# Recurrent block: VectorE's order of work within a head

## The edit

In VectorE's list, `masked(s - 1)` and `states(s - 1)` now stand ahead of `differences(s)`, and `inner_keys(s)` stands ahead of `gated(s - 1)` and of the last split. No instruction is added or taken away, and the other engines' lists are the same.

```diff
             for s in range(HG):
                 split(4 * s + 3)
-                differences(s)
-                split(4 * s + 4)
                 if s >= 1:
                     masked(s - 1)
                     states(s - 1)
+                differences(s)
+                split(4 * s + 4)
                 split(4 * s + 5)
+                inner_keys(s)
                 if s >= 1:
                     gated(s - 1)
                 split(4 * s + 6)
-                inner_keys(s)
```

## What the kernel has to compute

```python
def step(S, inp):
    qc, kc, vc, gc = inp
    b = jnp.cumsum(gc, axis=-2)
    diff = b[..., :, None, :] - b[..., None, :, :]
    decay = jnp.exp(jnp.where(mask[:, :, None], diff, -jnp.inf))
    attn = jnp.einsum('bhtsk,bhsk->bhts', decay * qc[..., :, None, :], kc)
    o = jnp.einsum('bhts,bhsv->bhtv', attn, vc) + jnp.einsum('bhtk,bhkv->bhtv', qc * jnp.exp(b), S)
    b_last = b[..., -1:, :]
    S = jnp.exp(b_last[..., 0, :])[..., None] * S + jnp.einsum('bhsk,bhsv->bhkv', kc * jnp.exp(b_last - b), vc)
    return S, o
...
h = x @ w_in
q, f, i, g = jnp.split(h, [HGRN_F_DIM, 2 * HGRN_F_DIM, 2 * HGRN_F_DIM + D_MODEL], axis=-1)
q = jax.nn.silu(q.astype(jnp.float32))
fg = lb + (1.0 - lb) * jax.nn.sigmoid(f.astype(jnp.float32))
k = 1.0 - fg
logf = jnp.log(fg)
...
o = rms_norm_2(o, g_norm) * jax.nn.silu(g.astype(jnp.float32).reshape(B, T, HGRN_HEADS, HGRN_V_DIM))
return o.reshape(B, T, D_MODEL).astype(dt) @ w_o
```

## The kernel as it stood

| what | before |
|---|---|
| device time, median of 3 (lowest to highest) | 1865.22 us (1864.23 to 1865.68) |
| the profiled execution, its time | 1865.66 us |
| its span in the profile | 1863.9 us |
| mean granted TensorE clock | 0.986 |
| TensorE busy, whole span | 1783.9 us (96%) |
| VectorE busy | 924.6 us (50%) |
| ScalarE busy | 796.6 us (43%) |
| TensorE idle before the inner product (L3134), until VectorE's inner keys (L3351) | 4.1 us, once |
| first and last matmul of the inner product (L3134) | 1215.7 us, 1414.6 us |

### Its profile

The page is one execution under the profiler, slowest core; times in us unless marked ns, Lnnn a source line. Parts: engine busy times, 40 slices in busy tenths (PEclk is TensorE's granted clock), DMA queues, the critical chain, the costliest instruction groups (busy, mean ns, idle before and its releaser), DMA issues. The chain is left out here.

```text
span 1863.9 us, 31746 instructions
## 1 busy us (share of the span) xinstructions
PE 1783.9 (96%) x12692; PEld 1399.7 (75%) x12692; DVE 924.6 (50%) x1686; ACT 796.6 (43%) x1376; POOL 238.1 (13%) x199
## 2 busy tenths in 40 slices
PE   6999999899999999999999999999998999999996
PEld 5676666576775666778888888778887788888885
DVE  4673554545558795363333333664555643333333
ACT  4543444355443545463232332765654443232222
POOL 2011223000125000030000000322311110000000
PEclk9999999899999999999999999989999999999998
DMA  5231101200112000222333333222220233333331
GB/s 191 90 97 62 36 25 36 86 24 13 46 64 57 29 31 12 69 91 90 98 93 101 90 102 92 84 80 69 70 79 24 91 96 95 101 90 101 92 100 46
DMA packets 40218, 137.18 MB, mean 74 GB/s; under 512 B 5088, under 2 KB 5536, under 8 KB 39840
## 3 DMA queue, kind: packets, MB, share of 16 engines
q1 hardware_dynamic: 39232, 133.22, 23.2%
q10 hardware_dynamic: 864, 2.23, 0.3%
HBM read 132.55 MB, written 2.10 MB: 72 GB/s over the span
## 5 line engine op out<-in xcount | busy, mean ns | idle before, releaser
L150 DVE TENSOR_TENSOR big_parts<-ring,big_parts 128x1024 fp32r<-128x1024 f32 x181 | 226.2, 1253 | 515.4 <-ACT big_parts L145 514.0
L176 PE MATMUL bank<-h_parts,big_parts 128*128 128x512 f32 (+1 forms) x1024 | 403.1, 394 | 5.4 <-DVE big_parts L150 4.6
L177 PE MATMUL bank<-y_parts,big_parts 128*128 128x512 f32 (+1 forms) x1024 | 398.7, 389 | 0.0
L178 PE MATMUL bank<-h_parts,big_parts 128*128 128x512 f32 (+1 forms) x1024 | 398.5, 389 | 0.0
L145 ACT ACTIVATE big_parts<-ring 128x1024 fp32r<-128x1024 f32 x181 | 191.1, 1059 | 362.6 <-PE bank L178 361.2
L176 PEld LDWEIGHTS bank<-h_parts,big_parts 128*128 128x128 f32 x1024 | 193.1, 189 | 46.6 <-DVE big_parts L150 5.0
L178 PEld LDWEIGHTS bank<-h_parts,big_parts 128*128 128x128 f32 x1024 | 192.9, 188 | 40.0
L177 PEld LDWEIGHTS bank<-y_parts,big_parts 128*128 128x128 f32 x1024 | 193.1, 189 | 37.6
L177 PE MATMUL bank<-work_parts,big_parts 128*128 128x512 f32 x384 | 149.6, 389 | 0.0
L176 PE MATMUL bank<-big_parts 128*128 128x512 f32 x352 | 137.3, 390 | 0.0
L178 PE MATMUL bank<-big_parts 128*128 128x512 f32 x352 | 137.1, 389 | 0.0
(11 more groups left out here) (434 smaller groups left out, 2861.0 us busy)
## 6 DMA issues: line engine op xcount, KB each, us to landing
ring<-in_wstream SPq DMA_DIRECT2D x229, 512.0 KB, 3.6
x<-in_xt SPq DMA_DIRECT2D x8, 512.0 KB, 7.0
out_t<-x SPq DMA_DIRECT2D x8, 256.0 KB, 2.0
work<-in_memt ACTq DMA_DIRECT2D x1, 1024.0 KB, 7.8
y<-in_cw SPq DMA_DIRECT2D x1, 1024.0 KB, 5.1
cst<-in_cst ACTq DMA_DIRECT2D x1, 768.0 KB, 8.2
cos<-in_wstream SPq DMA_DIRECT2D x3, 256.0 KB, 2.5
sin<-in_wstream SPq DMA_DIRECT2D x3, 256.0 KB, 4.3
```

What stands on the lines that cost most here:

```text
L150: dve.tensor_tensor(self.place(n)[:, 1, :, :], self.ring[:, n % RING, :, :], self.place(n)[:, 0, :, :].bitcast(F32), ALU.subtract).then_in ...
L176: pe.matmul(out, w[0], x[0], start=start, stop=False, skip_group_check=True)
L177: pe.matmul(out, w[0], x[1], start=False, stop=False, skip_group_check=True)
L178: return pe.matmul(out, w[1], x[0], start=False, stop=stop, skip_group_check=True)
```

## Measured

The kernel now needs 1.3% more time.

| what | before | changed |
|---|---|---|
| device time, median of 4 (lowest to highest) | 1864.72 us (1863.12 to 1865.68) | 1890.63 us (1889.01 to 1892.38) |
| ratio to before, 95% interval | | 1.013 [1.0116, 1.0144] |
| the profiled execution, its span | 1863.9 us | 1890.6 us |
| mean granted TensorE clock | 0.986 | 0.983 |

What follows compares the result with a forecast made beforehand. TensorE was taken to bound the recurrent block, repeating every 29.16 us per head. From 1865.2 us, plus 22.4 for waits in seven heads, minus 3.7 in the first head, came 1883.9; predicted 1884 us, range 1876 to 1893.

Steps and rivals of the forecast that it cites:

- the lower clock: Waits in every head could lower TensorE's granted clock and cost some microseconds more; not counted in the sum.
- The chain: From the state update's end, states through ScalarE's squares take 13.4 us, so squares end at 1323.9 instead of 1319.6.
- the wait: TensorE, at the sums of squares in mid fourth projection, waits 3.0 us for squares, 3.2 with hand-overs between engines.
- Seven waits: TensorE's wait before the sums of squares happens in seven heads, adding about 22 us (22.4 in the sum).
- Gain in the first head: Inner keys moved ahead should be ready, giving back 3.7 us of TensorE's 4.1 us wait for them.
- Later heads, inner keys early in either order: After the first head, inner keys are ready before the inner product in both orders; no gain counted there.
- the case that the states cost nothing: ScalarE's slack keeps squares ahead of TensorE's sums; only the first head's gain remains, about 1861.5 us; faster by over 0.2%: 0.04.

## Looking back

### Why the prediction was right, and where its terms missed

The forecast was 1884 us (range 1876 to 1893) against 1890.6 measured: the direction and the main mechanism were right, and two costs, the lower clock and the end of the block, were left out of the sum. The time lies in the range because its upper side left room for them; the sum itself did not hold them.

- **Main cause.** VectorE's states of the last head wait for TensorE's state update. With them ahead of the new head's differences, ScalarE's logarithm, exponentials, query tile and then squares all come late, and TensorE, which used to run without a pause, stops before the sums of squares: 20.5 us in seven heads. With only the states moved and the inner keys left alone, the kernel took 1895.9 us against 1865.4 and had seven such waits, 20.3 us. With the sums moved 12 matmuls later on TensorE, the waits fell to 0.34 us and the time to 1872.7 us.
- **The chain, forecast at 13.4 us, the wait at 3.0 to 3.2 us.** Measured 13.4 us (the states began at 1317.83 us, the squares ended at 1331.26) and 3.06 us. Adding up the durations of one head in the old trace, in the new order, gave the wait within 5%.
- **Seven waits, forecast at 22.4 us.** Measured 20.5 us: the first was 2.1 us.
- **The lower clock, named as a possible extra but not counted: the term that was mis-sized.** Five of the six periods between the sums had a stretch of matmuls at 1.2 GHz, 1.6 us in a typical head (33.89 us against 32.28 in the one that had none). TensorE's matmuls took 9.5 us longer in the six, 9.1 of them in these five. With the pauses filled by multiplications of constants the granted clock stayed at 1.00 between the sums, the period was 32.3 us in each head, and the six periods were 9.0 and 9.6 us shorter in two profiles. The whole kernel won less: 5.6 us against the changed one on the same chip, and 0.8 us in a first comparison; of the 9.6 us, 3.1 were lost again at the end of the block and 1.1 ahead of the first sums. The section "HAM oscillation — how this bites in real kernels" of the page TensorE: Matmul & The Clock Gate of the Trainium skill describes the pattern in a kernel whose matmuls wait for a DMA in every turn of its loop: each turn starts at the lower clock. The trace agrees in the main, although the pauses here are shorter than in that kernel: in two profiles of the changed kernel 11 of 12 periods had such a stretch, typically with a granted clock of 0.95 over the period, and one stayed at 1.00.
- **Gain in the first head, forecast at 3.7 us.** Measured 4.3 us, if the new wait of 2.1 us before the first sums is set aside; but the forecast came near by luck. Inner keys made before the last split ended the wait of 4.1 us before the first inner product, and waits of 2.0 us took its place on the way to the sums. The other 2.2 us are matmuls that had run at the lower clock behind the wait of 4.1 us (TensorE's busy time fell from 38.56 to 36.33 us, the granted clock rose from 0.88 to 0.96), which the forecast did not look at. On top of the early states, the early inner keys are worth 4.2 us up to the first sums (44.62 us without, 40.45 with them). But it took both halves: with the inner keys alone moved, TensorE waited 1.7 us for copies and 3.0 us for the states instead, and the kernel took 1869.7 us, 4.4 us more than before. Its profile shows 1.1 us of these in the block; where the rest lies stays open. The forecast counted this gain also for the case that the states cost nothing, as if it needed only the inner keys; it needs both.
- **Later heads, inner keys early in either order.** Right: with only the inner keys moved the period stayed at 29.15 us.
- **Not foreseen: the end of the block**, 3.4 us longer from the seventh sums to the next stage (38.28 against 34.84 us), nearly all of it matmuls at the lower clock, behind the seventh wait and in the spreading of the inverse roots (4.57 against 2.94 us). In a second profile of the same kernel, where the spreading took 2.94 us, it was 2.0 us longer. Filling the seventh pause did not cure it: the stretch took 38.32 and 39.92 us in two profiles. TensorE then waited 2.8 us, before the change 0.9 us, for copies before the last state update. They hang on VectorE's means of the sums, which started 4.3 us after the sums instead of 2.4.

So the sum of terms, as measured: +20.5 for waits, +9.5 for the clock between the sums, -4.3 in the first head (2.2 us shorter although it holds 2.1 us of the waits), +3.4 at the end, together 29.1 us in the block; the profiled execution was 2.6 us earlier ahead of the block, which leaves about the 26 us that the times show.

### What to carry to other kernels

An engine that idles half the time still has an order that matters: before moving an item up in its list, ask what that item waits for, and add up everything that stands behind the displaced item on every other engine, until the engine that bounds the kernel asks for its result. Here a slack of 1.3 us (squares done at 1319.60, sums at 1320.92) became a wait of 3.06 us, and such a sum over one period found it. Then price each pause of TensorE, new or ended, with the clock of the matmuls behind it, not with its length alone; and count the end of one wait as a gain only after looking at the next waits on the same path.

### What the runs showed of the hardware

- The granted clock fell behind 17 of 18 pauses of 3.05 to 3.06 us, in two profiles of the changed kernel and the one with only the states moved. The exception is in the changed kernel: behind the pause that ended at 1399.09 us it stayed at 1.00. Behind the shorter first pause it fell in two of the three (2.12 and 1.46 us long) and stayed in the third (2.01 us). Behind pauses of 0.34 and 0.47 us, 18 of them in three profiles, it did not fall.
- When it fell varied. In one head matmuls restarted at 1331.88 us 0.23 us apart, and were 0.43 us apart only from 1333.15 on; behind the seventh pause of the same profile they were 0.43 us apart from 1432.39 on, right behind the restart at 1431.93.
- Matmuls of constants whose result nobody reads kept the clock at 1.00: in twelve periods of two profiles it was enough to fill about 2.75 us of a gap of 3.2 us.
- Executions of one kernel differ by up to 11.0 us (the kernel before on the second chip, 1863.7 to 1874.7 us, at mean granted clocks from 0.989 to 0.980), and the start of the same block lay between 1188.17 and 1196.48 us in eight profiles of programs that are the same up to there. Stretches cut out of the trace tell such kernels apart where single times do not.
